# Looked-up key numbers formed on GpSimd, and another walk of the gates eviction, in a streaming encoder step

## The diff under test

Four things are edited.

- phase_keys, who does the look-up: POOL gets a loop over the tiles and does the product of `hot` with `topf`, the three sums and the two last sums into `pick`, each waiting for the one before by a semaphore. DVE keeps the comparison that fills `hot`, signals it and goes on to the next tile. Before the comparison of a later tile DVE waits until POOL has used `hot`, and before the softmax sums it waits for all five tiles of `pick`.
- phase_keys, buffers: `hot` moves to another place in SBUF, away from DVE's scratch tile `rest`. `topf` gets a second buffer.
- phase_keys, types: `rank` and the row of slot numbers are bf16 in place of f32, so that both inputs of the comparison are bf16. A copy of the slot row is made once. The comparison walks as before.
- phase_gates, the eviction: the loop over the 128 keys is now outside and the one over the 4 tokens innermost. `stage` is written in runs of 4 elements (16 bytes), and PSUM is read with 512 bytes between two elements.

```diff
-    hot = sb("hot", 187, [P, NQ, TOPK, TOPK], BF16)
+    hot = sb("hot", 10, [P, NQ, TOPK, TOPK], BF16)
-    topf = sb("topf", 205, [P, NQ, TOPK], BF16)
+    topf = [sb(f"topf{i}", 205 + 0.5 * i, [P, NQ, TOPK], BF16) for i in range(2)]
-    rank = sb("rank", 146, [P, H, 2, TOPK])
+    rank = sb("rank", 146, [P, H, 2, TOPK], BF16)
+    slot = sb("slot16", 147, [P, TOPK], BF16)
...
+        @block.gpsimd
+        def _(pool):
+            step = Step(pool, S["picking"])
+            def sync(ins):
+                step(ins)
+                step.wait()
+            for t in range(NT):
+                pool.wait_ge(S["hot_ready"], t + 1)
+                sync(pool.tensor_tensor(hot[:], hot[:], topf[t % 2][:].unsqueeze(2).broadcast_to((P, NQ, TOPK, TOPK)), ALU.mult))
+                src = hot
+                for half in halves:
+                    w = half.shape[3]
+                    ins = pool.tensor_tensor(half[:], src[:, :, :, 0:w], src[:, :, :, w:2 * w], ALU.add)
+                    if src is hot:
+                        ins.then_inc(S["hot_used"], 1)
+                        pool.wait_ge(S["hot_used"], t + 1)
+                    else:
+                        sync(ins)
+                    src = half
+                pairs = src[:].rearrange("p (h i) k m -> p h i k m", i=2)
+                for i in range(2):
+                    ins = pool.tensor_tensor(pick[:, t, i, :].rearrange("p (h k) -> p h k", h=H), pairs[:, :, i, :, 0], pairs[:, :, i, :, 1], ALU.add)
+                    if i == 0:
+                        step(ins)
+                ins.then_inc(S["picked"], 1)
...
+            sync(dve.tensor_copy(slot[:], C["slot"]))
...
+                if t >= 2:
+                    dve.wait_ge(S["picked"], t - 1)
+                step(dve.tensor_copy(topf[t % 2][:], topi[:]))
...
-                sync(dve.tensor_tensor(hot[:].rearrange("p n k m -> p (n k) m"),
-                                       rank[:].rearrange("p h i k -> p (h i k)").unsqueeze(2).broadcast_to((P, NQ * TOPK, TOPK)),
-                                       C["slot"].unsqueeze(1).broadcast_to((P, NQ * TOPK, TOPK)), ALU.is_equal))
-                sync(dve.tensor_tensor(hot[:], hot[:], topf[:].unsqueeze(2).broadcast_to((P, NQ, TOPK, TOPK)), ALU.mult))
-                src = hot
-                for half in halves:
-                    w = half.shape[3]
-                    sync(dve.tensor_tensor(half[:], src[:, :, :, 0:w], src[:, :, :, w:2 * w], ALU.add))
-                    src = half
-                pairs = src[:].rearrange("p (h i) k m -> p h i k m", i=2)
-                for i in range(2):
-                    step(dve.tensor_tensor(by_head(pick[:, t, i, :]), pairs[:, :, i, :, 0], pairs[:, :, i, :, 1], ALU.add))
-                step.wait()
+                if t:
+                    dve.wait_ge(S["hot_used"], t)
+                dve.tensor_tensor(hot[:].rearrange("p n k m -> p (n k) m"),
+                                  rank[:].rearrange("p h i k -> p (h i k)").unsqueeze(2).broadcast_to((P, NQ * TOPK, TOPK)),
+                                  slot[:].unsqueeze(1).broadcast_to((P, NQ * TOPK, TOPK)), ALU.is_equal).then_inc(S["hot_ready"], 1)
+            dve.wait_ge(S["picked"], NT)
...
-                act.activation(stage[e][:, :, bass.ds(at, G)].rearrange("p i n -> p n i"), PS[:, g, :].rearrange("p (n i) -> p n i", n=G),
+                act.activation(stage[e][:, :, bass.ds(at, G)], PS[:, g, :].rearrange("p (n i) -> p i n", n=G),
```

More of the change, by code:

```diff
@@ L1597, in phase_keys @@
     htok = sb("htok", 122, [P, GT, D])
-    rank = sb("rank", 146, [P, H, 2, TOPK])
-    place, work = sb("place", 147, [P, H * TOPK]), sb("work", 147.5, [P, 2, H * TOPK])
+    rank = sb("rank", 146, [P, H, 2, TOPK], BF16)
+    slot = sb("slot16", 147, [P, TOPK], BF16)
+    place, work = sb("place", 148, [P, H * TOPK]), sb("work", 148.5, [P, 2, H * TOPK])
     flat_stat = env["stat"][:].rearrange("p a b -> p (a b)")
@@ L1602, in phase_keys @@
     env["env"].update(sel=sel, eidx=eidx, egate=egate, htok=htok)
-    names = "sk_psum sk_ready q_psum q_ready s_psum s_ready topped ranked gate_exp gates sel_psum sel_ready0 sel_ready1 h_psum h_turned step".split()
+    names = "sk_psum sk_ready q_psum q_ready s_psum s_ready topped ranked gate_exp gates sel_psum sel_ready0 sel_ready1 h_psum h_turned hot_ready hot_used picking picked step".split()
     S = {n: sem("pk_" + n) for n in names}
@@ L1729, in _ @@
                 dve.wait_ge(S["topped"], t + 1)
-                step(dve.tensor_copy(topf[:], topi[:]))
+                if t >= 2:
+                    dve.wait_ge(S["picked"], t - 1)
+                step(dve.tensor_copy(topf[t % 2][:], topi[:]))
                 pairs = top[:].rearrange("p (h i) k -> p h i k", i=2)
```

## The computation

```python
v1, i1 = lax.top_k(s1, PEER_TOPK)
v2, i2 = lax.top_k(s2, PEER_TOPK)
cand_s = (v1[..., :, None] + v2[..., None, :]).reshape(n, PEER_HEADS, PEER_TOPK * PEER_TOPK)
cand_i = (i1[..., :, None] * PEER_N_KEYS + i2[..., None, :]).reshape(...)
top_s, top_j = lax.top_k(cand_s, PEER_TOPK)
idx = jnp.take_along_axis(cand_i, top_j, axis=-1)
gate = jax.nn.softmax(top_s, axis=-1)
...
act = jax.nn.gelu(jnp.einsum('td,thkd->thk', xt, u_experts[it])) * gt
out = jnp.einsum('thk,thkd->td', act, v_experts[it])
```

## The kernel as it stood

| | |
|---|---|
| time, median of 3 runs | 2402.19 us (2400.85 to 2405.74) |
| time of the profiled execution | 2401.34 us |
| its span, first to last instruction | 2399.6 us |
| busy, share of the span | PE 87%, DVE 68%, POOL 37%, ACT 35% |
| mean granted TensorE clock | 0.957 of full speed |

### One profiled run, no edit

The page is one execution under the profiler, slowest core; times in us unless marked ns, Lnnn a source line. Parts: engine busy times, 40 slices in busy tenths (PEclk is TensorE's granted clock), DMA queues, the critical chain, the costliest instruction groups (busy, mean ns, idle before and its releaser), DMA issues.

```text
span 2399.6 us, 34976 instructions
## 1 busy us (share of the span) xinstructions
PE 2093.4 (87%) x12419; PEld 1826.7 (76%) x12419; DVE 1635.9 (68%) x3217; ACT 839.6 (35%) x1532; POOL 876.6 (37%) x708
## 2 busy tenths in 40 slices
PE   6997888688897993266499999999999999999997
PEld 6894676466755993155489989899889899999986
DVE  2413355334333899988478888888888888888888
ACT  2303344222321111299533333333333333333333
POOL 0001111000000000100167667767667667777762
PEclk9998999899998996599899999999999999999999
DMA  7311232333221000033699999999999999999994
GB/s 247 107 36 52 88 106 89 119 101 130 104 106 73 1 2 1 35 140 140 262 330 366 366 350 373 361 356 368 347 368 363 357 370 356 367 369 354 368 358 176
DMA packets 193494, 537.67 MB, mean 224 GB/s; under 512 B 19797, under 2 KB 76410, under 8 KB 191610
## 3 DMA queue, kind: packets, MB, share of 16 engines
q1 hardware_dynamic: 119376, 267.53, 31.4%
q0 software_dynamic: 73728, 268.47, 29.3%
q10 hardware_dynamic: 298, 0.55, 0.1%
HBM read 505.35 MB, written 31.15 MB: 224 GB/s over the span
## 4 chain that ended last, share of the span: by engine, by line
PE 47%; DMA 4%; issue 3%; DVE 2%; ACT 2%; SPq 0%; ACTq 0%; DVEq 0%; POOLq 0%; POOL 0%
PE PS L2107 20%; PE PS L2119 19%; PE PS L2096 4%; DMA u<-in_u_experts 3%; PE PS L1879 3%; ACT first L1899 1%; DMA vraw<-in_v_experts 1%; DMA gates<-stage 1%; DVE vacc L2170 0%; DVE first L1862 0%; DVE v_l L2197 0%; DVE rows L2156 0%; DVE yo L2183 0%; DVE yo L2187 0%; ACT stage L1906 0%
## 5 line engine op out<-in xcount | busy, mean ns | idle before, releaser
L2022 POOL DMA_INDIRECT rows<-in_u_experts,eidx x256 | 424.4, 1658 | 247.7 <-POOLq L160 166.9
L2107 PE MATMUL PS<-h_hi,uT_h 128*128 128x384 f32 x1024 | 355.4, 347 | 0.0
L2107 PE MATMUL PS<-h_hi,uT_l 128*128 128x384 f32 x1024 | 345.0, 337 | 0.0
L2107 PE MATMUL PS<-h_lo,uT_h 128*128 128x384 f32 x1024 | 344.0, 336 | 0.0
L2170 DVE SCALAR_TENSOR_TENSOR vacc<-rows,egate,vacc 128x1024 f32<-128x1024 f32 x254 | 329.6, 1298 | 2.2
L2146 DVE TENSOR_TENSOR uT_l<-PS,uT_h 128x512 fp32r<-128x512 f32 x256 | 177.2, 692 | 202.7 <-ACT uT_h L2042 202.7
L2156 DVE SCALAR_TENSOR_TENSOR rows<-rows,htok 128x1024 f32<-128x1024 f32 x256 | 310.1, 1216 | 6.6 <-DMA rows<-in_u_experts,eidx 6.5
L2119 PE MATMUL PS<-v_h,a_h 128*128 128x512 f32 x768 | 310.9, 405 | 0.0
L2119 PE MATMUL PS<-v_l,a_h 128*128 128x512 f32 x768 | 300.0, 391 | 0.0
L2022 POOL DMA_INDIRECT rows<-in_v_experts,eidx x256 | 271.4, 1060 | 58.9 <-issue 43.0
L2042 ACT ACTIVATE uT_h<-PS 128x512 fp32r<-128x512 f32 x256 | 153.1, 598 | 367.4 <-PE PS L2096 367.4
(11 more groups left out here) (342 smaller groups left out, 3618.1 us busy)
## 6 DMA issues: line engine op xcount, KB each, us to landing
u<-in_u_experts SPq DMA_DIRECT2D x128, 512.0 KB, 8.1
vraw<-in_v_experts SPq DMA_DIRECT2D x128, 512.0 KB, 5.7
gates<-stage SPq DMA_DIRECT2D x6, 4096.0 KB, 11.5
gt<-gates SPq DMA_DIRECT2D x32, 768.0 KB, 9.6
wada_b<-in_w_ada SPq DMA_DIRECT2D x16, 1024.0 KB, 5.1
wada<-in_w_ada SPq DMA_DIRECT2D x8, 1024.0 KB, 11.9
kc<-in_cache_sb_k SPq DMA_DIRECT2D x8, 1024.0 KB, 7.3
vc<-in_cache_sb_v SPq DMA_DIRECT2D x8, 1024.0 KB, 5.4
```

The costliest lines, as they stand in the source:

```text
L2022: pool.indirect_dma_start(out=rows[n % R][:], out_offset=None, in_=A["u_experts" if kind == "u" else "v_experts"][0], in_offset=bass.Indir ...
L2107: mm = pe.matmul(PS[:, 1, 0:DN], uT[q % 2][w][:, k, :], h[m][:, k, :], start=k == 0 and (w, m) == PASSES[0], stop=k == KD - 1 and (w, m) = ...
```

## A guess before measuring

Keys was taken as bound by DVE, gates by ACT, and nearly half the span as PE's untouched experts phase. Profiled 2401.34 us less 7.8 (look-up move) and 26.6 (eviction) gave 2367 us, range 2352 to 2397.

## On the chip

The kernel now needs 1.5% less time.

The changed kernel took 2368.2 us (median of 4 runs, 2357.67 to 2376.66) against 2403.97 us for the kernel before (4 runs). The ratio is 0.9847, 95% interval 0.9803 to 0.9892. The prediction was 2367 us, in a range of 2352 to 2397. A second measurement of the same changed kernel, on the chip of the last experiments, gave 2367.71 us (4 runs) and a ratio of 0.9857 (0.9838 to 0.9876). The profiled execution took 2370.11 us with a span of 2368.3, 31.3 us shorter than the span before.

A forecast was written before the change was run, and what follows sets the result against it.

The forecast's parts named there:

- What leaves DVE: Keys phase: product and sums moved to POOL take 5.3 us per tile off DVE, 21.2 us over four tiles.
- POOL's chain: Keys look-up on POOL: 18.7 us per tile, hidden in four tiles, exposed in the last at +13.4 us.
- DVE is not held during the top-16: Keys phase: POOL's sums end before DVE's two-input candidate sums and do not slow its top-16; costed at nothing.
- The comparison gains nothing: Keys comparison filling hot: stays at 4.43 us despite bf16 inputs, because its walk repeats each element 16 times; gain 0.
- The eviction's slot: Gates phase: eviction holds ACT 0.53 us instead of 0.84, if PSUM reads with 512 bytes between elements cost nothing.
- The loop that is late next: Gates phase: weighing, PE and eviction take 2.83 us for two rounds, 1.41 us a round; gain 26.6 us.
- The sum: Whole kernel: profiled 2401.34 us less 7.8 (keys) and 26.6 (gates) gives 2366.9, stated as 2367 us.
- the faster comparison: Rival, keys phase: the bf16 comparison runs twice as fast, 10.7 us less, 2356 us; chance 0.07.
- the slow POOL: Rival, keys phase: POOL needs twice the time in bf16, last tile +32 us, 2386 us; chance 0.06.
- both dearer PSUM reads: Rivals, gates eviction: spaced read costs what the write did (2393.5 us, chance 0.21) or more (2474 at twice, 0.06).
- the exclusion: Rival, keys phase: POOL instructions stop DVE's top-16, 75 us more, 2442 us, slower than before; chance 0.07.

The follow-up runs named there:

- the plain read: Changed kernel with the gates eviction reading PSUM element after element, still writing stage in runs of 4 (gates land in wrong places); 2366.47 us, single profiled execution.
- the other layout: Changed kernel with hot laid out slots outside, ranks inside, and slot numbers as a 16 x 16 tile; 2353.6 us, single execution.

## Review

### Why the prediction was right

- **What leaves DVE: right.** 5.3 us a tile; the period came out at 36.5 us where I said 36.7, PE stayed ahead.
- **POOL's chain: right in kind, 16% too large.** 18.7 us predicted, 16.1 measured from the comparison's end to the softmax sums. The term that was mis-sized is the price of an element. By 2.17 ns and 0.17 us, taken from the f32 rows, the product would take 9.1 us and the first sum 4.6; they took 7.93 and 4.06, and the step between these two is (7933 - 4063) / 2048 = 1.89 ns an element. How much of this is the type and how much the walk was not separated; that the walk counts is shown by the product's 7.1 us in the other layout. The tail cost 16.1 - 5.3 = +10.8 us in place of +13.4, which is nearly all of the difference between -7.8 and the measured -10.7 us of the keys phase.
- **DVE is not held during the top-16: right.** Shown by unchanged durations, and by the run that made POOL's chain longer, where the holding did appear, in the candidate sums. The margin is 20.5 - 16.1 = 4.4 us.
- **The comparison gains nothing: right**, by the type undone and by the walk changed.
- **The eviction's slot: right.** 0.53 us predicted for the time from its start to the next; starts in the trace lie 0.49 us apart from eviction to weighing (1063.45 to 1063.94). The assumption that carried most of the sum, a free PSUM read with 512 bytes between elements, held, shown by the plain read.
- **The loop that is late next: right.** I added 2.83 us for two rounds. The parts measured are 0.97 + 0.10 + 1.13 + 0.13 + 0.49 = 2.82. The round was 1.44 and not 1.41 us, for once in four rounds ACT goes from eviction to weighing in 0.60 us (1064.91 to 1065.51) and not 0.49, which I had left out. This falls where its loop of four rounds starts anew, but its cause is not shown: the run that weighs two rounds ahead has the same loop and 0.47 to 0.48 us throughout. Gates gave -24.4 us and not -26.6.
- **The sum.** The two phases gave -35.1 us where I had -34.4: the two errors of 2.9 and 2.2 us had opposite signs. The median is 1.2 us above 2367. The four runs of the changed kernel lie 19 us apart, and the two pieces that the change does not touch scatter by 9 and 11 us over the twelve profiles. So the closeness of the total is partly luck. The pieces repeat to about 1 us, so how close they came is no luck of the execution.

Of the rivals, the faster comparison needs another layout, the slow POOL and both dearer PSUM reads are refuted, and the exclusion exists but starts one group of DVE operations later than where the change puts POOL's work.

### What to carry to other kernels

Look at which side of a copy walks with a wide step: here the spaced SBUF write cost ACT 0.35 us of each 0.84, and moving the step to the PSUM read made it free. When work goes to a slower engine, the gain is what leaves the busy engine in the rounds with cover, less what the slower engine takes longer than the busy one did in the one round without cover (here 4 x 5.3 less 10.8 us); keep that last round where it was. And when a resource is relieved, add up the loop of waits that runs through it over two rounds before believing either "busy" column: weighing one round further ahead gave 8 us that no busy share showed.

### What the runs showed of the hardware that was not expected

- GpSimd needed 1.89 ns an element between its bf16 operations of 4096 and 2048 elements where its f32 rows gave 2.17, and 7.1 in place of 7.9 us for the same product when the repeated operand changed its walk.
- One repeated element in the innermost walk decides whether a two-input bf16 operation on VectorE takes 4.43 or 2.29 us for 4096 elements. It was seen for the first operand in the comparison and for the second in the product.
- In the kernel that weighs two rounds ahead, the evictions' recorded durations grew to 573/764/962 ns while their rounds became shorter. So a recorded duration on ScalarE was not the time for which the engine was held: the next weighing started 0.47 to 0.48 us after each eviction did.
